# Another rule for where a projection's matmul groups are slotted into a DeltaNet chain on TensorE

## The edit

The run lengths that say how many parts stand in front of each item become weights. `merge` now spreads the parts in proportion to the running sum of the weights. The order of the items, the order of the parts and the work of each are untouched; only where items fall among the parts differs. For example, the three `ct` items of the inversion stood behind 30, 32 and 32 parts and now stand behind 25, 28 and 30; from the third inversion stage on there is about one part in front of every item.

```diff
-_chain = [(10, ("norms",)), (3, ("decay", 0)), (1, ("decay", 1)), (0, ("broad", 1)), (1, ("unit",)), (2, ("decay", 2)),
-          (0, ("broad", 2)), (0, ("gram", 0)), (2, ("gram", 1)), (8, ("gram", 2)), (3, ("values", 0)), (0, ("values", 1))]
-INVERT_RUNS = [(0, 2, 0), (1, 2, 0), (4, 1, 0), (0, 2, 0), (6, 0, 2), (0, 0, 5), (0, 0, 1), (1, 1, 2), (0, 2, 0), (4, 0, 3),
-               (0, 0, 2), (0, 3, 0), (2, 0, 0), (2, 0, 0)]
-for _stage in range(len(INVERT)):
-    if _stage == len(INVERT) - 1:
-        _chain += [(0, ("recall", "A"))]
-    _chain += [(INVERT_RUNS[_stage][c], ("invert", _stage, c)) for c in range(CHUNKS)]
-_chain += [(4, ("apply", "0")), (0, ("apply", "A")), (3, ("state", "A")), (0, ("state", "0")), (0, ("recall", "B")),
-           (4, ("apply", "B")), (2, ("out",)), (2, ("squares",)), (0, ("out_norm",))]
+_chain = [(5, ("norms",)), (2.5, ("decay", 0)), (2, ("decay", 1)), (1.5, ("broad", 1)), (0, ("unit",)), (2, ("decay", 2)),
+          (1.5, ("broad", 2)), (1, ("gram", 0)), (2, ("gram", 1)), (2, ("gram", 2)), (1, ("values", 0)),
+          (1, ("values", 1))]
+for _stage in range(len(INVERT) - 1):
+    _chain += [(3 if _stage < 2 and c < 2 - _stage else 2 if _stage < 2 else 1, ("invert", _stage, c)) for c in range(CHUNKS)]
+_chain += [(1, ("recall", "A"))] + [(1, ("invert", len(INVERT) - 1, c)) for c in range(CHUNKS)]
+_chain += [(4, ("apply", "0")), (0, ("apply", "A")), (3, ("state", "A")), (0, ("state", "0")), (3, ("recall", "B")),
+           (3, ("apply", "B")), (3, ("out",)), (0, ("squares",)), (2, ("out_norm",))]
 
 
 def merge(chain, parts):
 
-    plan, used = [], 0
-    for run, item in chain:
-        plan += parts[used:used + run] + [item]
-        used += run
+    total = sum(weight for weight, _ in chain)
+    plan, seen, used = [], 0, 0
+    for weight, item in chain:
+        seen += weight
+        want = int(seen * len(parts) / (total + 2))
+        plan += parts[used:want] + [item]
+        used = want
     return plan + parts[used:]
```

## What the kernel has to compute

```python
kb = k * beta[..., None]
a_mat = (jnp.where(strict, jnp.einsum('bhnid,bhnjd->bhnij', kb, k) * decay, 0.0)
         + jnp.eye(DN_CHUNK, dtype=jnp.float32))
rhs = jnp.concatenate([v * beta[..., None], kb * jnp.exp(gc)[..., None]], axis=-1)
sol = lax.linalg.triangular_solve(a_mat, rhs, left_side=True, lower=True, unit_diagonal=True)
...
def step(s, inp):
    q_i, k_i, u_i, w_i, qk_i, g_i = inp
    v_new = u_i - jnp.einsum('bhcd,bhde->bhce', w_i, s)
    o_i = (jnp.einsum('bhcd,bhde->bhce', q_i * jnp.exp(g_i)[..., None], s)
           + jnp.einsum('bhij,bhje->bhie', qk_i, v_new))
```

## Baseline

| | before |
|---|---|
| median of 3 runs | 2877.08 us (2874.84 to 2877.15) |
| profiled execution: time / span | 2877.15 us / 2875.6 us |
| TensorE (PE) busy | 2587.3 us, 90% |
| VectorE (DVE) busy | 1895.5 us, 66% |
| ScalarE (ACT) busy | 1373.3 us, 48% |
| GpSimd (POOL) busy | 571.9 us, 20% |
| granted TensorE clock, mean | 0.975 of full speed |

### One profiled run, no edit

One profiled execution on the slowest core, in us unless ns is written; L12 is line 12 of the kernel. 1 busy time (PEld: TensorE's weight loads), 2 busy tenths in 40 slices (PEclk: granted clock), 3 DMA queues, 4 the chain that ended last, 5 costly groups with the idle time before them and its releaser, 6 DMA issues. The chain is left out here.

```text
span 2875.6 us, 51977 instructions
## 1 busy us (share of the span) xinstructions
PE 2587.3 (90%) x17133; PEld 2449.0 (85%) x17133; DVE 1895.5 (66%) x3056; ACT 1373.3 (48%) x2263; POOL 571.9 (20%) x716
## 2 busy tenths in 40 slices
PE   2458999999989789999999999898999999998697
PEld 2458999999989788898889888898888898887597
DVE  2878888888863446667766676434676667666443
ACT  1024343333333435656666656423666665765432
POOL 2402222221211202212122112101212211222010
PEclk9999999999999889999999999999999999999899
DMA  9565666666653232222222212333222222221132
GB/s 235 189 237 191 229 229 229 229 227 230 233 196 130 80 139 78 73 73 69 77 73 73 80 69 77 113 125 142 67 78 75 73 73 69 77 73 51 48 131 95
DMA packets 115499, 362.09 MB, mean 126 GB/s; under 512 B 29056, under 2 KB 31232, under 8 KB 114560
## 3 DMA queue, kind: packets, MB, share of 16 engines
q1 hardware_dynamic: 69408, 252.74, 25.4%
q0 software_dynamic: 21200, 87.04, 9.0%
q10 hardware_dynamic: 24848, 21.76, 2.9%
HBM read 345.76 MB, written 15.73 MB: 126 GB/s over the span
## 5 line engine op out<-in xcount | busy, mean ns | idle before, releaser
L449 PE MATMUL bank<-h_hi,w_hi 128*128 128x384 f32 x2576 | 938.4, 364 | 46.7 <-DVE h_lo L1113 33.1
L451 PE MATMUL bank<-h_hi,w_lo 128*128 128x384 f32 x2576 | 872.3, 339 | 0.0
L450 PE MATMUL bank<-h_lo,w_hi 128*128 128x384 f32 x2576 | 871.2, 338 | 0.0
L417 DVE TENSOR_TENSOR w_lo<-raw,w_hi 128x1024 fp32r<-128x1024 f32 x418 | 538.7, 1293 | 381.8 <-ACT w_hi L409 343.8
L409 ACT ACTIVATE w_hi<-raw 128x1024 fp32r<-128x1024 f32 x418 | 440.2, 1059 | 570.5 <-PE bank L451 542.4
L449 PEld LDWEIGHTS bank<-h_hi,w_hi 128*128 128x128 f32 x2576 | 491.2, 191 | 65.5 <-issue 42.7
L450 PEld LDWEIGHTS bank<-h_lo,w_hi 128*128 128x128 f32 x2576 | 492.4, 191 | 9.2 <-issue 3.6
L451 PEld LDWEIGHTS bank<-h_hi,w_lo 128*128 128x128 f32 x2576 | 489.9, 190 | 0.0
L1078 DVE SCALAR_TENSOR_TENSOR ada_terms<-raw_ada,cond_rows 128x1024 f32<-128x1024 f32 x256 | 312.6, 1221 | 11.1 <-DMA raw_ada<-in_late 6.7
L449 PE MATMUL bank<-y_hi,w_hi 128*128 128x384 f32 x768 | 263.7, 343 | 31.4 <-DVE y_lo L1183 21.7
L450 PE MATMUL bank<-y_lo,w_hi 128*128 128x384 f32 x768 | 262.6, 342 | 0.0
(11 more groups left out here) (218 smaller groups left out, 3813.4 us busy)
## 6 DMA issues: line engine op xcount, KB each, us to landing
raw<-in_stream SPq DMA_DIRECT2D x482, 512.0 KB, 3.3
raw_ada<-in_late POOLq DMA_DIRECT2D x128, 512.0 KB, 3.6
x_kept<-y POOLq DMA_DIRECT2D x2, 3072.0 KB, 9.8
y<-x_kept POOLq DMA_DIRECT2D x2, 3072.0 KB, 10.4
bias<-in_rpb ACTq DMA_DIRECT2D x16, 256.0 KB, 7.0
S<-in_state ACTq DMA_DIRECT2D x16, 256.0 KB, 2.6
out_state_out<-s_out ACTq DMA_DIRECT2D x16, 256.0 KB, 2.0
y<-in_x ACTq DMA_DIRECT2D x1, 3072.0 KB, 19.7
```

Source lines behind the costliest of these rows:

```text
L417: nc.vector.tensor_tensor(w_lo[:, mk % SPLIT_SLOTS, :], raw[:, raw_n % RAW_SLOTS, :], w_hi[:, mk % SPLIT_SLOTS, :].bitcast(F32), ALU.subtr ...
L449: nc.tensor.matmul(bank[:, 0:T], w_hi[:, slot, w], hi[:, kt, :], start=kt == 0, stop=False)
L450: nc.tensor.matmul(bank[:, 0:T], w_hi[:, slot, w], lo[:, kt, :], start=False, stop=False)
L451: last = nc.tensor.matmul(bank[:, 0:T], w_lo[:, slot, w], hi[:, kt, :], start=False, stop=kt == KT - 1)
```

## Measured

The edit cost 2.2% of the run time.

The changed kernel takes 2942.63 us (2937.52 to 2944.89) against 2877.11 for the kernel before: a ratio of 1.0223, 95% interval 1.0205 to 1.0242, 65.5 us slower. The prediction said 2908 us.

The account below looks back on a forecast made before the run. The prediction took TensorE to bound the DeltaNet turns, busy 66.84 of 70 us. Waits cancel (1.7 us a turn off and on), returns add 38 us to 2877, trimmed to 2908 us, range 2870 to 2945.

Parts of the forecast that it names:

- TensorE sets the pace in these turns: DeltaNet turns: TensorE is busy 66.84 of 70 us, so only its waits and its switches between parts and items move time.
- The waits that are gained and lost cancel: TensorE's waits on VectorE: about 1.7 us a turn off in the inversion, about 1.7 us added in later stages.
- Each return from an item to a part costs 0.09 us: Switches on TensorE: 28 more returns a turn at 0.09 us, 2.5 us a turn, 38 us over 15 turns.
- Some returns fall beside waits: DeltaNet turns: waits absorb some of the returns, so the sum of 2877 + 38 is trimmed to 2908 us.
- Slower: Whole kernel: predicted direction, 2908 us against 2877, with chance 0.73, against 0.15 for faster and 0.12 for the same.

## Review

### Why the direction was right and the size too small

The main cause of the 65 us is that TensorE waits longer in the DeltaNet turns for products that VectorE has not yet read, because VectorE works through its list in order and the weight split stands in front of those reads. With VectorE's share of the split cut from 1024 to 64 columns the changed kernel took 2847.4 us instead of 2942.6, and with both engines' shares cut the kernel before took 2841.1 us and the changed one 2834.5: the difference was gone. No run cut VectorE's convolution taps, so their share in these waits is not shown.

At full clock a turn grew from 92.47 to 96.92 us, 67 us over the 15 turns. Waits counted from start to start (for each matmul of the chain, what its distance from the matmul before exceeds the shortest one seen at that place) account for 15 x (7.32 - 4.24) = 46 us. The dearer mixing of items (products of the chain) and parts (three matmuls of the projection) accounts for 15 x (89.60 - 88.22) = 21 us. About 3 us go the other way: two turns of the kernel before had a stretch of 3.4 us at half the clock, and the turns of the changed kernel had none.

- *TensorE sets the pace in these turns, and only its waits and switches can move the time.* Right, but for those 3 us of clock: the work is the same (17133 matmuls), and the rest of the loss is found in the distances between starts on TensorE.
- *The waits that are gained and lost cancel.* This step failed. The prediction took 1.7 us a turn off and put 1.7 on. By starts 2.7 us went, but 5.8 came. The largest wait it named, 2.04 us behind VectorE's read of inv_x in the third stage of the inversion, did nearly go (from 2.23 to 0.23 us by starts; with only the later half of the new order it was 1.35, so moving the inversion's first items ahead did a part of it). What came is 1.42 and 0.96 us in the fourth and second stages, 1.7 us in the inversion's Newton steps, 0.7 before the output norms, 0.5 before the scan and 0.3 in the third stage. With one part before each item TensorE has 0.52 us of other work there, and a split takes VectorE 1.23 us or more. The prediction saw this mechanism, but sized it from the two smallest waits of the old order, and those do not show what a badly placed split costs. (It also read three waits in the turn; the profile has a fourth, 0.18 us for ScalarE's v_newB.)
- *Each return from an item to a part costs 0.09 us, 38 us in all.* This step was oversized by almost two. The count of returns was right, 32 and 60 a turn. But the reading compared only the second matmul of the part: 0.26 us after the first, against 0.17 inside a run. By the starts of single matmuls the first matmul of the part begins 28 ns after the item's last, while the next item would begin 56 ns (fp16) or about 110 ns (f32) after it, so a piece of the 0.09 is paid back. With fp16 products on both sides, the detour of one part takes 28 + 258 + 174 + 178 = 638 ns, against 56 + 3 x 174 = 578 for the same matmuls without it. Orders with 32 and 36 returns have turns of 88.2 us without their waits, orders with 53 and 60 of 89.5 to 89.6; over the 28 returns added that is 0.05 us each, 19 to 21 us in all instead of 38.
- *Some returns fall beside waits, so the sum is trimmed from 2915 to 2908.* No run shows this term, and it led away from the result: even 2915 is 28 us under it. A wait term 46 us too small, a switch term 17 us too large and the trim of 7 left the forecast 35 us short.
- *Slower.* The way was right in part by luck: the forecast got it from the switches alone, which hold 21 of the 65 us, and the term that holds most of the loss stood at nothing.

The Trainium skill ("TensorE: Matmul & The Clock Gate", section "Wait — 56ns, not 53.3ns?") gives about 56 ns from start to start for a warm matmul of 128 columns. This trace agrees: the median between two fp16 products of the inversion is 56 ns.

In the timeline of the kernel before, two items and the part behind them show how a return pays a piece back:

```profile
1599.92 0.40 PE L769 MATMUL bank<-inv_d,inv_g 128*128 128x128 f16 x4
1600.15 0.39 PE L769 MATMUL bank<-inv_g,inv_d 128*128 128x128 f16 x4
1600.35 0.42 PE L449 MATMUL bank<-h_hi,w_hi 128*128 128x384 f32 x1
```

The item followed by an item takes 0.23 us to the next start, the item followed by a part 0.20.

Whether an order with both few returns and few waits exists was not tried.

### What to carry to other kernels

When work of one engine is interleaved with a chain that other engines must read, a place in the order is worth what those engines are doing at that moment: mark their long, fixed pieces first and give the chain a run of parts there (advice drawn from these waits; no run tried such an order anew). An even spread does not do this, and neither does grouping: putting each stage's three items together cut the returns from 60 to 36 a turn and still cost 20 us more. To price a switch, add up starts over the whole detour and not one gap of it; and count waits on a pipelined engine by starts, since its idle column showed 4.7 us a turn where 7.3 were lost.

### What the runs showed of the hardware that was not expected

VectorE's split took much longer where a GpSimd product of two SBUF tensors was already running. In the changed kernel:

```profile
1498.29 1.79 POOL L1503 TENSOR_TENSOR inv_d<-inv_c,consts 128x512 f16<-128x512 f32 x1 [1.01 <-DVE inv_c L1293]
...
1498.91 2.27 DVE L418 TENSOR_TENSOR w_lo<-raw,w_hi 128x1024 fp32r<-128x1024 f32 x1
...
1501.10 0.68 DVE L1346 TENSOR_TENSOR inv_e<-bank,consts 128x512 f16<-128x512 f32 x1
...
1501.83 0.40 PE L770 MATMUL bank<-inv_d,inv_e 128*128 128x128 f16 x4 [0.80 <-DVE inv_e L1346]
```

With both shares of the split narrow, in the changed order:

```profile
1200.90 1.80 POOL L1505 TENSOR_TENSOR inv_d<-inv_c,consts 128x512 f16<-128x512 f32 x1 [1.02 <-DVE inv_c L1295]
...
1201.47 1.31 DVE L420 TENSOR_TENSOR w_lo<-raw,w_hi 128x64 fp32r<-128x64 f32 x1
...
1213.49 0.23 DVE L420 TENSOR_TENSOR w_lo<-raw,w_hi 128x64 fp32r<-128x64 f32 x1 [0.20 <-ACT w_hi L411]
```

The whole split takes 2.27 us beside GpSimd and 1.23 alone; even the one of 64 columns takes 1.31 against 0.23, and ends just after GpSimd's instruction (1202.78 against 1202.70). The delay is a block of about 1.05 us and not a slower rate. The Trainium skill ("SBUF — State Buffer", section "SBUF: two separate sides") says that a VectorE operation with two SBUF inputs and a GpSimd operation that reads SBUF share a port pair under an exclusive lock, held for the whole instruction. This trace agrees.

It bears on the loss too. The last two rows of the first fence are the wait of 0.96 us in the second stage (0.80 as shown): VectorE's read of the product stands right behind this longer split. No run kept the split whole and took GpSimd's instruction away, so how much of that wait is GpSimd's is not shown.
